# FOX projections in Strassen's scheme: seven products of quarters for each of seven weight pieces, in a one-core decoder trunk

## The edit

Each of the pieces K0, K1, v0, v1, q0, q1 and g0 (the first half of the gates) is multiplied in Strassen's scheme, in Winograd's form. The contraction (1024) is cut in two, the tokens (256) in two and the columns (512) in two, which gives eight products of quarters in the plain way and seven here (A1, B1, A2, B2, C1, C2, C3). VectorE makes four sums of weight quarters for a piece (T1 to T4), which overwrite the quarters in the ring, and four sums of quarters of the tokens for each source (S1 to S4), kept in a ring slot that is left without a piece. The results are added up in the tiles `k_f`, `q_f`, `v_f` and `gT_f`: ScalarE copies A1, and VectorE adds the others, then scales keys, queries and gates. ScalarE scales the values and splits keys and queries into heads. T1 and S3 of the first piece stand in VectorE's order inside the last round of the first layer's experts. The last three products of g0 stand among the first three heads. The forget product is a loop of its own. The pieces' places in the ring, and the semaphore counts that go with them, move accordingly.

```diff
+SUMS_HOME = FOX_BASE % RING
+FOX_AT = {"K0": 1, "K1": 2, "v0": 3, "v1": 4, "q0": 5, "q1": 6, "g0": 7, "g1": 9, "y0": 10, "y1": 11}
+SEVEN = ["K0", "K1", "v0", "v1", "q0", "q1", "g0"]
...
+HALVES = {"A1": "left0", "A2": "right0", "B1": "S1", "B2": "S4", "C1": "S2", "C2": "S3", "C3": "right1"}
+QUARTER = {"A1": (0, 0), "A2": (1, 0), "B1": (0, 1), "B2": (1, 1), "C1": (1, 1), "C2": (0, 0), "C3": (1, 0)}
+NEEDS = {"B1": ("S1", "T1"), "B2": ("S4",), "C1": ("S2", "T2"), "C2": ("S3", "T3"), "C3": ("T4",)}
...
+        half_sums = ring[:, SUMS_HOME, :].rearrange("p (a c t) -> p a c t", a=8, c=4)
...
+            src, first = {"k": (kvT, 0), "f": (foxT, 4)}[x]
+            if name[0] == "S":
+                return half_sums[:, first + int(name[1]) - 1]
+            left, t = 0 if name[:-1] == "left" else 4, int(name[-1])
+            return src[:, left:left + 4, t * P:(t + 1) * P]
...
+            w = ring[:, (FOX_BASE + FOX_AT[p]) % RING, :].rearrange("p (c n) -> p c n", c=DC)
+            return w[:, 4 * r:4 * r + 4, 2 * P * c:2 * P * (c + 1)]
...
+        def out_at(p, t, half):
+            m = int(p[1])
+            if p[0] == "v":
+                return v_f[:, t, m * HALF + 2 * P * half:m * HALF + 2 * P * (half + 1)]
+            cols = slice(t * P, (t + 1) * P)
+            n0 = 4 * m + 2 * half
+            if p[0] == "g":
+                return gT_f[:, n0:n0 + 2, cols]
+            return {"K": k_f, "q": q_f}[p[0]].rearrange("p (n o) t -> p n o t", o=2)[:, n0:n0 + 2, 0, cols]
...
-            def v_and_f(names, i):
-                await_piece(i)
+            def forget_gates():
                 pe.wait_ge(sem("wf_in"), 32)
-                w = ring[:, i % RING, :].rearrange("p (c n) -> p c n", c=DC)
-                forget = fill("f_f")
-                for t, name in enumerate(names):
-                    b = fill(name)
+                b = fill("f_f")
+                for t in range(TC):
                     for c in range(DC):
-                        x = kvT[:, c, t * P:(t + 1) * P]
-                        mm = pe.matmul(b[:, :], x, w[:, c, :], start=(c == 0), stop=(c == DC - 1))
-                        mf = pe.matmul(forget[:, t * FH:(t + 1) * FH], x, wf[:, c, :], start=(c == 0), stop=(c == DC - 1))
-                    full(mm, name)
-                full(mf, "f_f")
+                        mm = pe.matmul(b[:, t * FH:(t + 1) * FH], kvT[:, c, t * P:(t + 1) * P], wf[:, c, :],
+                                       start=(c == 0), stop=(c == DC - 1))
+                full(mm, "f_f")
...
+            def product(p, key):
+                if key == "A1":
+                    await_piece(FOX_BASE + FOX_AT[p])
+                b = fill(p + key)
+                x = source_of(p)
+                for n in NEEDS.get(key, ()):
+                    pe.wait_ge(sem("sums"), SUMS.index(n + (x if n[0] == "S" else p)) + 1)
+                xs, ws = x_half(x, HALVES[key]), quarter_of(p, *QUARTER[key])
+                if p[0] == "v":
+                    for c in range(4):
+                        mm = pe.matmul(b[:, 0:2 * P], xs[:, c, :], ws[:, c, :], start=(c == 0), stop=(c == 3))
+                else:
+                    for u in range(2):
+                        for c in range(4):
+                            mm = pe.matmul(b[:, u * P:(u + 1) * P], ws[:, c, u * P:(u + 1) * P], xs[:, c, :],
+                                           start=(c == 0), stop=(c == 3))
+                full(mm, p + key)
...
             pe.wait_ge(sem("kvT_left"), 2)
+            pe.wait_ge(main[0].h_added, (ROUNDS - 1) * QUARTERS + 1 + START)
+            product("K0", "A1")
+            pe.wait_ge(main[0].h_added, ROUNDS * QUARTERS + START)
+            product("K1", "A1")
             pe.wait_ge(sem("kvT_right"), 4)
-            pe.wait_ge(main[0].h_added, (ROUNDS - 1) * QUARTERS + 2 + START)
-            down_cols(["f_k0", "f_k1"], FOX_BASE, kvT)
-            pe.wait_ge(main[0].h_added, ROUNDS * QUARTERS + START)
             pe.wait_ge(sem("foxT_left"), 2)
+            forget_gates()
             pe.wait_ge(sem("foxT_right"), 4)
+            product("K0", "B1")
+            product("K0", "A2")
             b = fill("f_rb")
             pe.wait_ge(sem("rstd_spread"), 1)
             for t in range(TC):
                 mm = pe.matmul(b[:, t * P:(t + 1) * P], upto[:, P:2 * P], rstd_d[:, t, :], start=True, stop=True)
             full(mm, "f_rb")
-            down_cols(["f_k2", "f_k3"], FOX_BASE + 1, kvT)
-            v_and_f(["f_v00", "f_v01"], FOX_BASE + 2)
-            along_cols(["f_v10", "f_v11"], FOX_BASE + 3, kvT)
-            b = fill("f_c")
-            await_evacuated(pe, "f_f")
-            pe.matmul(b[0:FH, 0:T], lf_n[:, 0, :], upto[:], start=True, stop=False)
-            full(pe.matmul(b[0:FH, P:T], lf_n[:, 1, :], upto[:, 0:P], start=False, stop=True), "f_c")
-            down_cols(["f_q0", "f_q1"], FOX_BASE + 4, foxT)
-            down_cols(["f_q2", "f_q3"], FOX_BASE + 5, foxT)
-            down_cols(["f_g0", "f_g1"], FOX_BASE + 6, foxT)
-            await_evacuated(pe, *[f"f_{n}{i}" for n in "kq" for i in range(4)])
-            await_evacuated(pe, *[f"f_v{i}{t}" for i in range(2) for t in range(TC)])
+            product("K0", "B2")
+            for j in range(1, len(SEVEN)):
+                if j == 2:
+                    b = fill("f_c")
+                    await_evacuated(pe, "f_f")
+                    pe.matmul(b[0:FH, 0:T], lf_n[:, 0, :], upto[:], start=True, stop=False)
+                    full(pe.matmul(b[0:FH, P:T], lf_n[:, 1, :], upto[:, 0:P], start=False, stop=True), "f_c")
+                if j > 1:
+                    product(SEVEN[j], "A1")
+                product(SEVEN[j - 1], "C1")
+                product(SEVEN[j], "B1")
+                product(SEVEN[j - 1], "C2")
+                product(SEVEN[j], "A2")
+                product(SEVEN[j - 1], "C3")
+                product(SEVEN[j], "B2")
             pe.wait_ge(sem("c_row"), 16 * FH)
             gated_f = [gT_f[:, c, :] for c in range(DC)]
             for i in range(FH + 4):
                 if i == EARLY:
-                    down_cols(["f_g2", "f_g3"], FOX_BASE + 7, foxT)
+                    down_cols(["f_g2", "f_g3"], FOX_BASE + FOX_AT["g1"], foxT)
                 if i < FH:
+                    if i % 8 == 0:
+                        pe.wait_ge(sem("finished"), 5 + i // 8)
                     b = fill(f"f_s{i}")
                     pe.matmul(b[:, 0:P], q_f[:, i, 0:P], k_f[:, i, 0:P], start=True, stop=True)
                     full(pe.matmul(b[:, P:3 * P], q_f[:, i, P:T], k_f[:, i, :], start=True, stop=True), f"f_s{i}")
+                if i < EARLY:
+                    product(SEVEN[-1], f"C{i + 1}")
...
+            def spread_first(p):
+                await_full(act, p + "A1")
+                freed(a.copy(out_at(p, 1, 0), part(p, "A1")), p + "A1")
+            def finish(p):
+                m = int(p[1])
+                if p[0] == "v":
+                    act.wait_ge(sem("rstd_spread"), 1)
+                    await_evacuated(act, p + "A2", p + "B2", p + "C2", p + "C3")
+                    for t in range(TC):
+                        vs = v_f[:, t, m * HALF:(m + 1) * HALF]
+                        ins = a.activation(vs, vs, ACT.Copy, scale=stat[:, 2, t:t + 1])
+                else:
+                    act.wait_ge(sem("scaled"), {"K": 1, "q": 3}[p[0]] + m)
+                    pairs = {"K": k_f, "q": q_f}[p[0]].rearrange("p (n o) t -> p n o t", o=2)[:, 4 * m:4 * m + 4]
+                    step(a.copy(pairs[0:FD, :, 1, :], pairs[FD:P, :, 0, :]))
+                    ins = a.copy(pairs[FD:P, :, 0, :], pairs[FD:P, :, 1, :])
+                ins.then_inc(sem("finished"), 1)
...
+            for j in range(1, len(SEVEN)):
+                if j == 2:
+                    await_full(act, "f_c")
+                    freed(a.mul(c_neg[:], bank("f_c")[0:FH, 0:T], -float(FD) ** 0.5), "f_c")
+                    await_evacuated(act, "f_c")
+                if j > 1:
+                    spread_first(SEVEN[j])
+                    finish(SEVEN[j - 2])
+                if j == 3:
+                    act.wait_ge(sem("finished"), 2)
+                    for hh in range(FH):
+                        act.dma_start(k_f[FD:FD + 1, hh, :], c_neg[hh:hh + 1, :]).then_inc(sem("c_row"), 16)
...
                     ins.then_inc(sem("exp_done"), 1)
+                if i == 0:
+                    finish(SEVEN[-2])
                 if i == EARLY - 1:
+                    gate_f(0)
+                    gate_f(1)
...
                                 take_left(kvT, 2, "kvT_left")
+                                dve.wait_ge(landed[(FOX_BASE + 1) % RING], 16 * ((FOX_BASE + 1) // RING + 1))
+                                summed.add("T1K0")
+                                dve.wait_ge(sem("kvT_left"), 2)
+                                summed.add("S3k")
...
+                    if which[0] == "S":
+                        def half(n):
```

(227 more changed lines are left out.)

17 lines of the change are left out of this document (6 added, 11 removed).

## The computation

```python
def shared_kv(h, kv_norm, kv_w, kv_b_f):
    proj = rmsnorm(h, kv_norm) @ kv_w
    k, v, f = jnp.split(proj, [FOX_WIDTH, 2 * FOX_WIDTH], axis=-1)
    ...
    log_f = jax.nn.log_sigmoid((f + kv_b_f).astype(jnp.float32))
    c = jnp.cumsum(log_f, axis=1).transpose(0, 2, 1)
    return k, v, c

def fox_mixer(x, k, v, c, w_in, w_out):
    q, og = jnp.split(x @ w_in, [FOX_WIDTH], axis=-1)
    ...
    o = forgetting_attention(q, k, v, c).reshape(b_, s_, FOX_WIDTH)
    return (o * jax.nn.sigmoid(og)) @ w_out
```

## The kernel as it stood

| | us |
|---|---|
| median of three runs | 1217.37 |
| lowest, highest | 1215.1, 1218.46 |
| profiled execution, its own time | 1216.26 |
| profiled execution, its span | 1214.5 |

### Its profile

One profiled execution on the slowest core, in us unless ns is written; L12 is line 12 of the kernel. 1 busy time (PEld: TensorE's weight loads), 2 busy tenths in 40 slices (PEclk: granted clock), 3 DMA queues, 4 the chain that ended last, 5 costly groups with the idle time before them and its releaser, 6 DMA issues.

```text
span 1214.5 us, 12747 instructions
## 1 busy us (share of the span) xinstructions
PE 880.2 (72%) x5293; PEld 443.2 (36%) x5293; DVE 202.0 (17%) x529; ACT 145.0 (12%) x325; POOL 79.3 (7%) x143
## 2 busy tenths in 40 slices
PE   8999996656565556569999999984656556564655
PEld 6655542222221212124676874631212121222121
DVE  2052321011010101010211162420101010101102
ACT  1353210000000000000201161210000000000002
POOL 1000018300000000000000000072000000000000
PEclk9999998778788878779999999997969787878878
DMA  9862789999999999999993435799999999999996
GB/s 350 294 239 100 292 357 428 427 426 430 429 426 430 427 430 428 426 430 412 387 368 140 162 116 208 275 428 427 427 427 428 429 428 427 429 428 428 428 419 236
DMA packets 66670, 444.20 MB, mean 366 GB/s; under 512 B 11689, under 2 KB 11697, under 8 KB 46146
## 3 DMA queue, kind: packets, MB, share of 16 engines
q1 hardware_dynamic: 66114, 443.57, 88.9%
q10 hardware_dynamic: 512, 0.02, 0.0%
HBM read 442.51 MB, written 1.05 MB: 365 GB/s over the span
## 4 chain that ended last, share of the span: by engine, by line
PE 49%; DMA 43%; SPq 3%; issue 2%; DVE 1%; ACT 1%; DVEq 0%; POOL 0%; POOLq 0%; ACTq 0%
DMA ring<-in_expert_w_down_dram 20%; DMA ring<-in_expert_w_gate_dram 12%; DMA ring<-in_expert_w_up_dram 11%; PE ps L951 9%; PE ps L742 9%; PE ps L978 7%; PE ps L754 6%; PE ps L782 5%; PE ps L936 2%; PE ps L920 2%; PE ps L996 2%; SPq L479 2%; PE ps L769 1%; SPq L472 1%; SPq L475 1%
## 5 line engine op out<-in xcount | busy, mean ns | idle before, releaser
L951 PE MATMUL ps<-ring,xT 128*32 128x512 f32 x1792 | 228.5, 668 | 161.3 <-DMA ring<-in_expert_w_up_dram 146.9
L978 PE MATMUL ps<-ring,xT 128*32 128x512 f32 x992 | 139.7, 720 | 114.8 <-DMA ring<-in_expert_w_down_dram 112.1
L951 PEld LDWEIGHTS ps<-ring,xT 128*32 128x32 f32 x1792 | 63.0, 121 | 316.4 <-issue 274.6
L978 PEld LDWEIGHTS ps<-ring,xT 128*32 128x32 f32 x992 | 36.1, 128 | 206.1 <-issue 162.6
L1645 DVE TENSOR_TENSOR h<-h,ps 128x512 f32<-128x512 f32 x64 | 43.9, 687 | 298.6 <-PE ps L996 298.5
L920 PE MATMUL ps<-area,xn 128*128 128x128 f32 x512 | 65.8, 289 | 26.1 <-DVE area L1611 16.3
L742 PE MATMUL ps<-area,ring 128*128 128x256 f32 x384 | 83.6, 379 | 0.0
L1635 DVE TENSOR_TENSOR xT<-xT,ps 128x512 f32<-128x512 f32 x16 | 11.0, 688 | 413.9 <-PE ps L951 393.2
L920 PEld LDWEIGHTS ps<-area,xn 128*128 128x128 f32 x512 | 62.4, 202 | 39.5 <-DVE h L1645 21.1
L742 PEld LDWEIGHTS ps<-area,ring 128*128 128x128 f32 x384 | 72.8, 190 | 10.5 <-issue 0.7
L996 PE MATMUL ps<-xT,rstd_bc 128*128 128x512 f32 x128 | 60.5, 615 | 0.0
(11 more groups left out here) (240 smaller groups left out, 694.7 us busy)
## 6 DMA issues: line engine op xcount, KB each, us to landing
ring<-in_expert_w_gate_dram SPq DMA_DIRECT2D x62, 2048.0 KB, 19.4
ring<-in_expert_w_up_dram SPq DMA_DIRECT2D x62, 2048.0 KB, 21.3
ring<-in_expert_w_down_dram SPq DMA_DIRECT2D x60, 2048.0 KB, 21.6
ring<-in_gla_w_in_dram SPq DMA_DIRECT2D x6, 2048.0 KB, 19.0
ring<-in_kv_w_dram SPq DMA_DIRECT2D x4, 2048.0 KB, 19.9
ring<-in_fox_w_in_dram SPq DMA_DIRECT2D x4, 2048.0 KB, 20.2
ring<-in_gla_w_out_dram SPq DMA_DIRECT2D x2, 2048.0 KB, 11.1
area<-in_expert_w_gate_dram SPq DMA_DIRECT2D x2, 2048.0 KB, 10.4
```

The lines of the kernel that those rows point to most:

```text
L951: mm = pe.matmul(PS[quarter(j), a, :], xgT[:, c, quarter(j)], ws[j][:, c, :], start=(c == 0), stop=(c == DC - 1))
L978: mm = pe.matmul(PS[quarter(j), 2 + half, :], hidT[:, f, quarter(j)], w, start=(f == 0), stop=(f == FC - 1))
```

## On the chip

| | before | after |
|---|---|---|
| median of five runs, us | 1216.03 | 1209.99 |
| lowest, highest | 1215.1, 1218.46 | 1208.17, 1211.08 |
| profiled execution, span | 1214.5 | 1206.4 |

What follows compares the result with a forecast made beforehand. The prediction took TensorE alone to bound the path from 593.27 us to the attention. Saving 10 us less 5.5 us (late start 2, T2 1.5, gates 2) left 4.5 us won, giving 1212.8 us, range 1206 to 1219.

Steps and rivals of the forecast that it cites:

- The stretch is TensorE's alone, and seven pieces save 10 us: From 593.27 us to the attention, TensorE alone is the path; seven pieces shrink by an eighth of their products, saving 10 us.
- What the stretch saves reaches the end: Behind the projections, buffers are filled and the last stage streams experts at a constant rate, so savings arrive nearly whole.
- VectorE fits behind TensorE: Per piece of the projections, VectorE's sums, additions and scaling take some 9.3 us and waits, against 12.5 us.
- The way to 1221 us: In the projections, VectorE's self-waits push its period past TensorE's, stalling each piece about 1.5 us more; slower given 0.15.
- TensorE starts some 2 us late, because VectorE makes T1 and S3 of K0 ahead of three additions: At the projections' start, T1 of K0 waits for K0's load ahead of three additions into h, delaying TensorE some 2 us.
- Nothing covers T2 of K0: 1.5 us: In the first key piece, B2 of K0 has no product behind it that covers T2, costing 1.5 us.
- The last products of g0 wait among the first heads for T3 and T4: 2 us: Among the attention's first heads, products of g0 wait for T3 and T4, queued behind softmax work and a scaling: 2 us.
- Sum: 5.5 us of losses, 4.5 won: For the whole change, 10 us saved less 5.5 us of late start and waits leaves 4.5 us won.

## Review

### Why the prediction came out right, and where it was off

The change moved the median from 1216.03 to 1209.99 us. The main cause is TensorE's arithmetic on the path. In what follows K0 and K1 are the two pieces of keys and g0 the first of gates; A1 to C3 are the products of a piece, and T1 to T4 and S3 sums that VectorE makes for them. The stretch is the time from the first product of the projections to the end of the second piece of gates, 117.3 us before. The seven pieces' products went from 7 x 13.82 = 96.7 us to 5 x 7 x 1.78 + 2 x 7 x 1.73 = 86.5 us, which gives 10.2 us, and new stops and the clock take back 4.9 us in one profile of the changed kernel and 6.4 in the other. That this arithmetic is what pays was shown by putting an eighth product of each piece back: the stretch grew by 14.1 us against the changed kernel's first profile, or by 12.5 us against its second, whose clock was alike, where the repeated products are worth 12.4, and the kernel became 7.8 us slower than the one before (1224.82 against 1217.05 us).

Point by point:

- *The stretch is TensorE's alone, and seven pieces save 10 us.* It was so: 10.2 us. (A piece of values was 32 records of 512 columns, not 64 as the prediction counted, but its 13.8 us were the same.) Halving the moving side from 256 to 128 columns halved a record's time, 0.216 to 0.111 us, so that the loading of twice as many weights cost nothing beyond the eighth that was saved.
- *What the stretch saves reaches the end.* It did: from the end of the stretch to the second layer's experts both kernels took 63.9 us, and the part behind that did not grow.
- *VectorE fits behind TensorE.* It did. The sums of 128x1024 took 1.22 us, a little more than the 1.16 assumed, and the prediction's terms for a piece add up to 9.1 us and not to its 9.3. The Trainium skill, page "VectorE: DVE Perf Modes", section "The TRN2 errata", has a float32 `tensor_tensor` addition take (N + 151)/0.96 ns; for 1024 elements that makes an estimate of 1224 ns, and the trace agrees (1217 to 1225). With 1.4 us more of VectorE's work in each of six pieces, TensorE stayed busy for 73.75 of 73.8 us and the kernel took 1210.12 us. The way to 1221 us, through a VectorE slower than TensorE by 1.5 us a piece, was closed (seven times 1.5 us on top of the forecast would have been 1223).
- *TensorE starts some 2 us late, because VectorE makes T1 and S3 of K0 ahead of three additions.* This step failed. The first product came 8.54 us after the start of the last down product's eight records, against 8.68 us before: the combining products of the last expert round held it, not VectorE. The load of K0 held VectorE up for only 0.69 us. What there was is a stop of 0.58 us ahead of A1 of K1 and 0.24 us for starting again. With T1 and S3 moved behind the additions into the residual stream the stop stayed, at 0.51 us, and the 8.54 us did not change; the additions ended no earlier either, because they wait for the combining products themselves. The two sums fell into time that VectorE had to spare. With the forget product's 16 narrow multiplications set between those of two other products, the profile gave the landing of K1's load as what ended that stop.
- *Nothing covers T2 of K0: 1.5 us.* It took 1.46 us and 0.24 us to get going again. With B2 computed ahead of A2 the stop vanished and did not come back elsewhere.
- *The last products of g0 wait among the first heads for T3 and T4: 2 us.* TensorE stood for 0.8 us ahead of C1, though for T2, which was not named, and for 0.6 us ahead of C3 for T4, and lost about 0.5 us in starting again: 2 us, in two other parts. There was no stop for T3.
- *Sum: 5.5 us of losses, 4.5 won.* The losses were 4.9 us in the first profile (0.8 ahead of A1 of K1, 1.7 for T2 of K0, 2.0 among the heads and 0.4 in smaller parts), and the stretch fell by 5.4 us, from 117.3 to 111.9. In the second profile they were 6.4 us and it fell by 3.8. That the 4.5 us lie between the two is in part luck: the late start was put 1.2 us too high, and the clock's 1.6 us were not in the sum at all.
- *What was left out.* Behind the forget product, 3.5 us of records with 16 moving columns, the granted clock fell from 1.00 to 0.50, from 2.4 to 1.2 GHz, for about 3.3 us, and 32 records took 5.29 instead of 3.67 us. The changed kernel's first profile did not show it, its second did, and so did four variants of it. In such a run the stretch is 113.5 us and the gain there 3.8 us. The kernel before had these narrow products one by one between products of 512 columns, and its clock stayed at 1.00. With them set between products of 128 columns in the changed kernel the clock held over them in the one trace taken, but fell 7 us later, behind a stop of 1.9 us, and the kernel's time was the same (1211.31 against 1211.41 us). In one variant TensorE had been busy at full clock without a stop for 13 us before the fall, so a stop is not needed for it. What else brings the clock down is not settled.

The two profiles of the changed kernel are 6.3 and 8.1 us shorter than the one of before, and the stretch 3.8 and 5.4, which leaves 2.5 and 2.7 us that lie outside and that the prediction does not have. Of these 0.6 to 0.8 us lie ahead of the first product, mostly because the last down weights landed earlier (584.2 and 583.9 against 584.6 us); four variants of the changed kernel scatter from 583.8 to 584.4 there. From the first gathering product of the second layer's experts to the end it took 438.1 us in both profiles of the changed kernel and 440.1 us in the one of before, at 411 and 410 GB/s. Variants of the changed kernel in which nothing of this part differs took 438.1 to 441.3 us, so whether the change has a share in it stays open. Going by these profiles the kernel gained more than the 4.5 us forecast for reasons that lie outside the projections.

### What to carry to other kernels

Where a profile shows an engine busy throughout with nothing before its records, price a change to its work by the records (here 10 us forecast, 10.2 measured); then look for the places in the new order where a sum has no product behind it to cover it, since here most of the loss sat there and none in the other engine's load. An engine that reads two thirds busy can have room for more: VectorE took 7.7 us more in 74 without a trace. And look at the granted clock behind every run of small matrix products, since here the engine read busy through such a run, and in five of six traces ran at half the clock behind it. The first profile of the changed kernel missed it.

### What the runs showed of the hardware

- The clock fell behind work, not only behind idle time. In six traces TensorE ran 32 records of 16 moving columns without a gap, 3.48 us, and in five of them it then had a granted clock of 0.50 for some 3.3 us. In one of these five it had been busy without a stop for 13 us, at 1.00, before the fall. The Trainium skill, page "TensorE: Matmul & The Clock Gate", section "What's actually happening", says that the throttled state is the default and that activity releases it. The traces agree as far as they go, and they add that the clock fell behind records of 16 columns that read as busy.
- Whether it falls differs from run to run of the same kernel: 1.00 in one profile, 0.50 in the next, at the same place.
- The same narrow products set one by one between products of 128 columns, 7 us in all, left the clock at 1.00 in the one trace taken.
- A load of 128x128 weights reads 190 ns and a record of 128 columns followed the one before at 0.111 us: the weight loads overlap one another (551 of them fit into 73.6 us, where they would take 105 us end to end), and TensorE was busy for 73.58 of these 73.6 us.
- A record of 16 columns, each with its own load of 128x128 weights, took 0.109 us (32 in 3.48 us), hardly less than one of 128 columns. So halving the moving side paid in full from 256 to 128 columns, and by this figure it would gain next to nothing below that; no run went there with the large products.
